# Delta rule products with the stationary operand cut from 128 to two times 64 columns

**Profile.** The page is one execution under the profiler, slowest core; times in us unless marked ns, Lnnn a source line. Parts: engine busy times, 40 slices in busy tenths (PEclk is TensorE's granted clock), DMA queues, the critical chain, the costliest instruction groups (busy, mean ns, idle before and its releaser), DMA issues.

```text
span 2768.3 us, 33790 instructions
## 1 busy us (share of the span) xinstructions
PE 2749.8 (99%) x14076; PEld 2260.0 (82%) x14076; DVE 1478.1 (53%) x1742; ACT 838.6 (30%) x905; POOL 212.8 (8%) x205
## 2 busy tenths in 40 slices
PE   9999999999999999999999999999999999999998
PEld 7778877887888888789788888888888888888888
DVE  7456567853546554534865454444445454545455
ACT  5335346533312333322422122121222121212214
POOL 4003100530000000010100000000000000000034
PEclk9999999999999999999999999999999999999999
DMA  6225312442222211322332222322222222223242
GB/s 224 84 84 215 113 62 76 172 152 92 98 92 91 77 64 45 122 91 107 137 107 92 105 93 92 107 92 94 105 92 98 101 91 103 95 92 107 92 153 91
DMA packets 45914, 290.52 MB, mean 105 GB/s; under 512 B 5680, under 2 KB 9904, under 8 KB 12224
## 3 DMA queue, kind: packets, MB, share of 16 engines
q1 hardware_dynamic: 40064, 260.48, 26.3%
q0 software_dynamic: 5552, 27.86, 2.8%
q10 hardware_dynamic: 144, 0.01, 0.0%
HBM read 268.41 MB, written 16.78 MB: 103 GB/s over the span
## 4 chain that ended last, share of the span: by engine, by line
PE 98%; DVE 1%; ACT 0%; DMA 0%; issue 0%; DVEq 0%; POOL 0%; SPq 0%; ACTq 0%; POOLq 0%
PE ps L1357 10%; PE ps L1358 10%; PE ps L1359 10%; PE ps L680 10%; PE ps L681 10%; PE ps L682 10%; PE ps L1375 5%; PE ps L1374 5%; PE ps L1373 5%; PE ps L1254 1%; PE ps L1253 1%; PE ps L1252 1%; PE ps L845 1%; PE ps L844 1%; PE ps L846 1%; PE ps L985 1%
## 5 line engine op out<-in xcount | busy, mean ns | idle before, releaser
L1454 ACT ACTIVATE w_hi<-raw 128x2048 fp32r<-128x2048 f32 x227 | 434.6, 1915 | 1156.5 <-PE ps L1359 468.3
L2042 DVE TENSOR_TENSOR w_lo<-raw,w_hi 128x2048 fp32r<-128x2048 f32 x228 | 528.2, 2316 | 460.4 <-ACT w_hi L1454 460.4
L1357 PE MATMUL ps<-h_hi,w_hi 128*128 128x512 f32 x1280 | 497.9, 389 | 0.0
L1358 PE MATMUL ps<-h_lo,w_hi 128*128 128x512 f32 x1280 | 497.9, 389 | 0.0
L1359 PE MATMUL ps<-h_hi,w_lo 128*128 128x512 f32 x1280 | 497.9, 389 | 0.0
L680 PE MATMUL ps<-h_hi,w_hi 128*128 128x512 f32 x1216 | 488.6, 402 | 4.4 <-DVE h_lo L2047 4.4
L682 PE MATMUL ps<-h_hi,w_lo 128*128 128x512 f32 x1216 | 474.3, 390 | 0.0
L681 PE MATMUL ps<-h_lo,w_hi 128*128 128x512 f32 x1216 | 474.1, 390 | 0.0
L1359 PEld LDWEIGHTS ps<-h_hi,w_lo 128*128 128x128 f32 x1280 | 240.2, 188 | 49.9
L1357 PEld LDWEIGHTS ps<-h_hi,w_hi 128*128 128x128 f32 x1280 | 240.2, 188 | 49.9
L1358 PEld LDWEIGHTS ps<-h_lo,w_hi 128*128 128x128 f32 x1280 | 240.2, 188 | 49.8
(11 more groups left out here) (451 smaller groups left out, 3024.1 us busy)
## 6 DMA issues: line engine op xcount, KB each, us to landing
raw<-weights SPq DMA_DIRECT2D x231, 1024.0 KB, 4.8
x_spill<-X POOLq DMA_DIRECT2D x8, 1024.0 KB, 8.0
x_res<-x_in SPq DMA_DIRECT2D x4, 1024.0 KB, 6.8
x<-X POOLq DMA_DIRECT2D x4, 1024.0 KB, 4.5
x_res<-x SPq DMA_DIRECT2D x4, 1024.0 KB, 6.8
X<-x_spill POOLq DMA_DIRECT2D x4, 1024.0 KB, 9.1
x_back<-x_spill POOLq DMA_DIRECT2D x4, 1024.0 KB, 9.0
out<-y_acc SPq DMA_DIRECT2D x16, 256.0 KB, 2.1
```

Source lines behind the costliest of these rows:

```text
L1357: pe.matmul(o, w_hi[:, s % 2, w], h_hi[:, t, :], start=(t == 0), stop=False)
L1358: pe.matmul(o, w_hi[:, s % 2, w], h_lo[:, t, :], start=False, stop=False)
L1454: A(w_hi[:, slot, :], raw[:, slot, :], ACT.Copy).then_inc(w_hi_ready, 1)
L2042: V.tensor_tensor(w_lo[:, slot, :], raw[:, slot, :], w_hi[:, slot, :].bitcast(F32), ALU.subtract).then_inc(w_ready, 1)
```

**Old kernel.**

- median of 3 runs: 2770.08 us (2769.78 to 2771.85)
- the profiled execution's own time; its span: 2770.18 us; 2768.3 us
- PE busy: 2749.8 us (99% of the span), 14076 matmul passes
- PE's weight loads (PEld): 2260.0 us (82%)
- DVE, ScalarE (ACT) busy: 1478.1 us (53%), 838.6 us (30%)
- PE in the chain that ended last: 98%
- granted TensorE clock, mean: 0.999
- scan outputs, L1153 and L1154: 56 passes each, 128*128 stationary, 128x64 moving
- query factors L1082, `w` products L1095: 64 passes each, 64*128 stationary, 64x64 moving
- gate sums, L976: 8 passes, 128*128 stationary, 128x16 moving

**Reference program.**

```python
    w = jnp.einsum('bhncs,bhnsd->bhncd', T, kb * jnp.exp(gcum)[..., None])
    u = jnp.einsum('bhncs,bhnsd->bhncd', T, vc * bc[..., None])
    attn = jnp.where(causal, jnp.einsum('bhncd,bhnsd->bhncs', qc, kc) * decay, 0.0)
    q_g = qc * jnp.exp(gcum)[..., None]
    ...
    def step(state, inp):
        q_i, a_i, u_i, w_i, k_i, gl_i = inp
        v_new = u_i - jnp.einsum('bhck,bhkv->bhcv', w_i, state)
        o_i = jnp.einsum('bhck,bhkv->bhcv', q_i, state) + jnp.einsum('bhcs,bhsv->bhcv', a_i, v_new)
        state = state * gl_i[..., None, None] + jnp.einsum('bhck,bhcv->bhkv', k_i, v_new)
        return state, o_i
```

**Patch.** Each product named below had 128 stationary columns and wrote all 128 partitions of its PSUM region. It becomes two matmuls with 64 stationary columns, one into partitions 0 to 63 and one into 64 to 127, with the same moving operand. This is done for the gate sums (4 matmuls), the query factors (32), the `w` products (32) and the scan outputs (4 in chunk 0, and 28 pairs of accumulating matmuls). In a scan output both halves of the `v_new` product come first and then both halves of the state product. Semaphores are signalled by the last matmul, as before.

```diff
                 for k in range(4):
-                    mm = pe.matmul(ps[:, 4, 16 * k:16 * k + 16], gdn_c[:, k, :], gate, start=True, stop=True)
+                    for m in range(2):
+                        r = slice(64 * m, 64 * m + 64)
+                        mm = pe.matmul(ps[r, 4, 16 * k:16 * k + 16], gdn_c[:, k, r], gate, start=True, stop=True)
                 mm.then_inc(sem("g_summed"), 1)
...
                             r = slice(64 * j, 64 * j + 64)
-                            mm = pe.matmul(ps[:, b0 + j, 64 * c:64 * c + 64], q_row[r, 8 * i + c:8 * i + c + 1].broadcast_to([64, 128]),
-                                           ident[r, r], start=True, stop=True)
+                            for m in range(2):
+                                mm = pe.matmul(ps[64 * m:64 * m + 64, b0 + j, 64 * c:64 * c + 64],
+                                               q_row[r, 8 * i + c:8 * i + c + 1].broadcast_to([64, 64]), ident[r, r],
+                                               start=True, stop=True)
...
                             r, x = slice(64 * j, 64 * j + 64), slice(64 * c, 64 * c + 64)
-                            mm = pe.matmul(ps[:, b0 + j, x], k_be[r, 2 * i + c // 4, 128 * (c % 4):128 * (c % 4) + 128], inv_t[r, i, x],
-                                           start=True, stop=True)
+                            for m in range(2):
+                                at = 128 * (c % 4) + 64 * m
+                                mm = pe.matmul(ps[64 * m:64 * m + 64, b0 + j, x], k_be[r, 2 * i + c // 4, at:at + 64], inv_t[r, i, x],
+                                               start=True, stop=True)
...
-                hs = slice(128 * h, 128 * h + 128)
-                o = ps[:, 3 if c // 2 % 2 else 7, 128 * h + 64 * (c % 2):128 * h + 64 * (c % 2) + 64]
+                b, at = (3 if c // 2 % 2 else 7), 128 * h + 64 * (c % 2)
                 a = attn_z[:, h, 64 * c:64 * c + 64]
-                if c == 0:
-                    pe.matmul(o, tokens_at(V_T, h % 2, 0), a, start=True, stop=True).then_inc(sem("o_done"), 1)
-                    return
-                pe.matmul(o, v_new[:, c % 3, 128 * (h % 2):128 * (h % 2) + 128], a, start=True, stop=False)
-                pe.matmul(o, state[:, c % N_STATES, hs], tokens_at(Q_T, h % 2, c)[:, 64 * (h // 2):64 * (h // 2) + 64],
-                          start=False, stop=True).then_inc(sem("o_done"), 1)
+                for m in range(2):
+                    v = v_new[:, c % 3, 128 * (h % 2) + 64 * m:128 * (h % 2) + 64 * m + 64] if c else \
+                        tokens_at(V_T, h % 2, 0)[:, 64 * m:64 * m + 64]
+                    mm = pe.matmul(ps[64 * m:64 * m + 64, b, at:at + 64], v, a, start=True, stop=(c == 0))
+                for m in range(2 if c else 0):
+                    mm = pe.matmul(ps[64 * m:64 * m + 64, b, at:at + 64], state[:, c % N_STATES, 128 * h + 64 * m:128 * h + 64 * m + 64],
+                                   tokens_at(Q_T, h % 2, c)[:, 64 * (h // 2):64 * (h // 2) + 64], start=False, stop=True)
+                mm.then_inc(sem("o_done"), 1)
```

**After the run.** Run time stayed within half a per cent, down by 0.30%.

The changed kernel takes 2762.21 us (median of 7 runs, 2761.59 to 2763.36) against 2770.08 us for the kernel before, run beside it (7 runs, 2769.62 to 2772.12). The ratio is 0.9970 with a 95% interval of 0.9961 to 0.9979: faster by 7.9 us. The forecast was 2764.1 us, 6.0 us less than before. The profiled execution after has a span of 2759.7 us, 8.6 us less than the 2768.3 us before.

What follows compares the result with a forecast made beforehand. TensorE, busy for 99% of the span, was taken to bound the kernel. Scan outputs (5.7 and 0.4 us) and gate sums (0.4 us) give 6.5 us less, query factors and w products 0.4 us more: 2764.1 us, range 2762.0 to 2767.6 us.

Steps and rivals of the forecast that it cites:

- That TensorE bounds the kernel here, and that cheaper passes reach the end: Where the change acts, TensorE is busy 99% of the span, with no idle time in the projections behind the scan.
- The scan output: 0.445 to 0.24 us: Each of 28 scan outputs drops to about 0.24 us, two halves costing 0.060 us instead of 0.111 us: 5.7 us less.
- The query factors and w products: Twice as many passes at 0.030 us instead of 0.056 us: each group from 3.6 to 3.8 us, 0.4 us more in all.
- The scan's sum: All scan outputs together: 5.7 us less for 28 outputs and another 0.4 us for the 4 of chunk 0.
- their 0.4 us: Gate sums, at 0.10 us a pass before the change, get about 0.4 us cheaper.
- The recurrence has room: In the scan, state ready at 1115.73 us, taken at 1116.63 us; TensorE comes 0.4 us earlier, so no new wait.
- The strongest way to the other side: Halves take turns instead of overlapping: scan outputs gain nothing, query factors and w products add 7.2 us; chance of slower 0.03.

**Why the prediction missed part of the gain.**

The main cause of the measured 7.9 us is that float32 products with 64 moving columns were held up by their 128 stationary columns, and that halves of 64 columns start twice as often and run side by side. Before, passes in one part of the array started 0.112 us apart; with halves, 0.059 us. A scan output fell from 0.45 to 0.23 us, and the query factors and `w` products from 3.79 us each to 2.09 and 2.22 us. With the scan outputs alone put back the kernel took 2766.47 us, with the query factors and `w` products alone put back 2765.17 us, against 2762.21 us.

**That TensorE bounds the kernel here, and that cheaper passes reach the end.** Right. The traces save 8.35 us in the four changed groups, and the span is 8.6 us shorter, 0.4 us of it ahead of any changed product. What was gained at the scan was kept: behind it both kernels take 1634.7 us to the end.

**The scan output: 0.445 to 0.24 us.** Right for the output itself: eight in a row stand 0.235 us apart. The price came from a group with the same shape, 128 rows, 64 stationary and 64 moving columns in two parts in turn. The Trainium skill, in "TensorE: Matmul & The Clock Gate", section "LDWEIGHTS (loading the stationary operand)", puts a weight load at its column count divided by 1.2, in ns. By that page the estimate is 107 ns for 128 columns and 53 ns for 64. The traces agree within 6 ns with the distances measured here, 112 and 59 ns.

**The query factors and w products: forecast 0.4 us more, measured 3.3 us less.** This is the step that failed, and its sign was wrong. The prediction took 0.030 us as the price of every 64-column pass. But that number was 0.059 us shared by two parts in turn. These products have 64 rows as well, so after the change four quarters of the array take turns, and the same 0.059 us holds four passes: 128 passes in 2.09 us, 0.015 us each. With the same passes ordered so that only two quarters took turns the two groups needed 3.43 us each and the kernel 2764.28 us. That run shows that the number of parts in turn decides, and not the narrow operand alone. The Trainium skill, in "TensorEngine Tiling (Array Packing)", section "Key Properties", says that different tiles can load weights and multiply in parallel; the traces agree, with four passes started 0.007 us apart.

**The scan's sum: forecast 6.1 us less, measured 4.8 us less by the trace, 4.3 us by the times.** The passes were priced right and the changes between them were left out. In the kernel before, the first full pass behind a scan output came 0.20 us after the start of a group that itself needs 0.22 us, and the next one 0.31 to 0.32 us later. After the change these are 0.22 us behind a group that needs 0.12 us, and 0.34 us: some 0.13 us lost at each return, 13 times in the scan. That is some 1.7 us. About 0.5 us of it comes back where a scan output follows the product of `w` and the state, which has 64 columns too: this product holds TensorE for 0.49 us instead of 0.59 us in five of six steps. What is left, about 1.2 us, is an estimate from these starts and close to the missing 1.3 us. Moving one pair of outputs next to that product, so that a step has one return fewer, took the step from 4.10 to 3.95 us, the scan from 30.37 to 29.37 us, and the kernel, in one run, to 2761.21 us. The section "Key Properties" of "TensorEngine Tiling (Array Packing)" in the Trainium skill says that changing the tiling mode, not merely the tile, drains TensorE. The trace agrees with a cost at such changes; whether it is a drain, no run here shows.

**The two errors against each other.** The first hid 3.7 us of gain and the second 1.3 us of loss. The forecast of 6.0 us less came near the measured 7.9 us because they partly cancel, and that is luck. The gate sums gave 0.3 us of their 0.4 us.

**The recurrence has room.** Right. The state was ready 0.9 us before TensorE took it, and after the change PE has no new wait in the scan; with the reordered outputs the step even ran at 3.95 us.

**The strongest way to the other side, halves that take turns, for 2777.2 us.** It did not occur. In these runs halves overlapped wherever neighbouring matmuls lay in different parts. Even with both products of a scan output's lower half put ahead of both of the upper half, an output in a row stayed at 0.23 us, as TensorE started passes of the upper half beside those of the lower one.

**What to carry to other kernels.**

Price small matmuls by the set, not by the pass: count the parts of the array that neighbouring matmuls fill, and read from a trace how far apart the sets start. In these traces that distance followed the larger of the stationary and the moving column count, so cutting 128 stationary columns in two paid with 64 or fewer moving columns (0.112 to 0.059 us) and hardly at all with 128 (0.67 against 0.71 us for a group of state additions). Order the matmuls so that all parts take turns at short distance, and keep products of one tiling together, as each return to full passes cost about 0.13 us here.

**What the runs showed of the hardware that was not expected.**

- Four quarters of the array start their float32 passes 0.007 us apart and repeat every 0.059 us, the same distance as with two parts: 128 passes in 2.09 us against 64 in 2.09 us.
- TensorE does not start float32 passes strictly in program order. With each scan output's four passes of the lower half put ahead of the four of the upper half, it started two passes of the upper half ahead of two of the lower one, and an output stayed at 0.23 us. It did not do so over 32 passes that stood ahead of the other half in the query factors, which ran in pairs for most of 3.43 us.
- The granted clock can differ between executions of the same instructions. The gate sums start at 955.67 us in one kernel and at 957.28 us in another with the same instructions before them: in the second the granted clock was 0.50 from 21.5 to 24.5 us, where it was 1.00 in the first. In the kernel with one return fewer in each step it was 0.50 from 2744.6 to 2747.8 us, at the last matmuls, where it cost about 0.5 us. Single runs that differ by 1 us therefore say less than the stretch that was changed. A median of few runs shifts too: the changed kernel's seven times lie at 2761.6 to 2762.3 us and at 2763.1 to 2763.4 us. That this gap is the same early fall of the clock is likely from its size, and no trace of those runs shows it.
